# Packing two query blocks into every attention step of a streaming-encoder kernel: five block steps per head group instead of six or seven

### What is the reference?

```python
# A: two score maps of 64 features each, one value of 128
s = einsum(q, k) * 64 ** -0.5 + alibi;  p = softmax(where(visible, s, -1e30))
w = p[0] - lam * p[1];                  o = w @ v          # then an rmsnorm of o
# B: two heads; visible: k_pos <= q_pos; decay from cumulated log-forget values
p = softmax(where(visible, s + cum_q - cum_k, -1e30));      o = p @ v
# C: two heads; visible: the block's own chunks and 8 chunks before (at most 640 keys per block)
p = softmax(where(visible, s + table[clip(q_pos - k_pos)], -1e30)); o = p @ v
```

### What was edited?

`SLOTS` now packs two blocks into each of the first steps. A and B: [7], [6, 0], [5, 1], [4, 2], [3, SAMPLE], that is five block steps where A had seven and B six. C: [7, 2], [6, SAMPLE], [5, 1], [4, 0], [3], five where it had six. Both steps behind them stay, and the 216 dense matmuls are shared out anew: ends at 36, 68, 96, 124, 152, 184, 216 in all three kinds. The second block of a step begins right behind the first one's last tile (`tile(k)`), across the bank boundary where need be. In a packed step a block that crosses column 512 is cut there (`pieces(k)`): 640 keys are now 512 and 128, 768 are 512 and 256, 896 are 512 and 384. No second block crosses a bank in these plans. `banks(k)` gives the banks that a block touches, and `bank_until` now names the last block of the step that shares one. DVE reads a packed block as one run of columns across the banks. Where two dense tiles end in one step, DVE empties the first of them ahead of the turned probabilities, as it did in the three-block step before. In A, `low_keys` moves from step 8 to step 6 (the last one, as before).

```diff
--- before.py
+++ after.py
@@ -31,17 +31,16 @@
 C_BAND = 640
 SAMPLE = 8
 
-SLOTS = {"A": [[7], [6], [5], [4], [3, 2], [1, SAMPLE], [0]],
-         "B": [[7], [6], [5], [4], [3, 2, 0], [1, SAMPLE]],
-         "C": [[7], [6], [5], [4], [3, 2, 0], [1, SAMPLE]]}
-TILE_AT = [0, 4, 7]
+SLOTS = {"A": [[7], [6, 0], [5, 1], [4, 2], [3, SAMPLE]],
+         "B": [[7], [6, 0], [5, 1], [4, 2], [3, SAMPLE]],
+         "C": [[7, 2], [6, SAMPLE], [5, 1], [4, 0], [3]]}
 
 SLOTS_LAST = [[2], [1], [0], [5], [4], [3], [7], [6], [SAMPLE]]
 
 
-SLOT_END = {"A": [28, 56, 82, 106, 132, 156, 174, 194, 216],
-            "B": [28, 56, 82, 106, 146, 172, 194, 216],
-            "C": [26, 50, 74, 98, 146, 170, 194, 216],
+SLOT_END = {"A": [36, 68, 96, 124, 152, 184, 216],
+            "B": [36, 68, 96, 124, 152, 184, 216],
+            "C": [36, 68, 96, 124, 152, 184, 216],
             "last": [0, 14, 30, 46, 63, 85, 107, 129, 150, 171, 192]}
 VALUES_AT = 4
 
@@ -121,11 +120,25 @@
 
     def tile(self, k):
 
-        return TILE_AT[self.spot(k)[1]]
+        return sum(len(key_tiles(self.att, self.order[k1])) for k1 in self.blocks(self.spot(k)[0]) if k1 < k)
+
+    def banks(self, k):
+
+        a = self.tile(k)
+        return set(t // 4 for t in range(a, a + len(key_tiles(self.att, self.order[k]))))
+
+    def pieces(self, k):
+
+        n, a = block_of(self.att, self.order[k])[2], P * self.tile(k)
+        if len(self.blocks(self.spot(k)[0])) == 1:
+            w = n // banks_of(n)
+            return [(b, 0, b * w, w) for b in range(banks_of(n))]
+        ends = [a] + [c for c in (512,) if a < c < a + n] + [a + n]
+        return [(x // 512, x % 512, x - a, y - x) for x, y in zip(ends, ends[1:])]
 
     def bank_until(self, k):
 
-        return max(k1 for k1 in self.blocks(self.spot(k)[0]) if k1 == k or self.tile(k1) // 4 == self.tile(k) // 4)
+        return max(k1 for k1 in self.blocks(self.spot(k)[0]) if self.banks(k1) & self.banks(k))
 
     def column(self, k):
 
@@ -1276,14 +1289,18 @@
 
                             _, _, n, b0 = block_of(kind, sec.order[k])
                             s, o = sec.spot(k)[0], P * sec.tile(k)
-                            q, bank, at = sec.score(k, m), 2 + 2 * m + o // 512, o % 512
+                            q, pieces = sec.score(k, m), sec.pieces(k)
                             dve.wait_ge(sem["ttr"], sec.at(i, "ttr", 2 * k + m))
                             dve.wait_ge(sem["S"], sec.at(i, "S", 2 * sec.bank_until(k) + m + 1))
                             dve.memset(hold[:, :], 0.0)
-                            nb = banks_of(n)
+                            if len(sec.blocks(s)) == 1 and len(pieces) == 2:
+                                out, src, add = (x.rearrange("p (b w) -> p b w", b=2) for x in (
+                                    PR[:, s % 2, m, 0:n], both(m), BIAS[:, 0 if kind == "A" else m, b0:b0 + n]))
+                                src = src[:, :, 0:n // 2]
+                            else:
+                                out, src, add = PR[:, s % 2, m, o:o + n], both(m)[:, o:o + n], BIAS[:, 0 if kind == "A" else m, b0:b0 + n]
                             dve.tensor_tensor_reduce(
-                                out=PR[:, s % 2, m, o:o + n].rearrange("p (b w) -> p b w", b=nb), in0=ps[:, bank:bank + nb, at:at + n // nb],
-                                in1=BIAS[:, 0 if kind == "A" else m, b0:b0 + n].rearrange("p (b w) -> p b w", b=nb), scale=1.0, scalar=3.0e38,
+                                out=out, in0=src, in1=add, scale=1.0, scalar=3.0e38,
                                 op0=ALU.add, op1=ALU.min, accum_out=NM[:, q:q + 1]).then_inc(sem["ttr"], 1)
 
                         def empty_turned(k):
@@ -1394,7 +1411,7 @@
                             for k in sec.blocks(s - 2):
                                 empty_output(k)
                             ended = steps_in(sec.pace, s) if sec.proj else []
-                            if len(sec.blocks(s)) == 3:
+                            if len(ended) == 2 and s < len(sec.slots):
                                 empty_dense(ended.pop(0))
                             if kind != "A":
                                 for k in sec.blocks(s - 1):
@@ -1410,7 +1427,7 @@
                                 dve.tensor_tensor(ct(XL, c, 7), OT[:, t0:t0 + w], ct(XH, c, 7).bitcast(f32), ALU.subtract)\
                                     .then_inc(sem["o7l"], 1)
                             if kind == "A":
-                                if s == 8:
+                                if s == len(sec.slots) + 1:
 
                                     low_keys(sec.at(i, "qkhi", 4))
                                 for k in sec.blocks(s - 2):
@@ -1617,13 +1634,11 @@
 
                         def block_scores(k):
                             q0, k0, n, _ = block_of(kind, sec.order[k])
-                            bank, at = 2 + sec.tile(k) // 4, sec.tile(k) % 4 * P
                             if sec.order[k] == SAMPLE:
                                 pe.wait_ge(sem["pad"], 2 * (sec.layer + 1))
                             half = [slice(0, 64), slice(64, P)]
-                            w = n // banks_of(n)
-                            for b, o in enumerate(range(0, n, w)):
-                                out = [ps[:, bank + 2 * m + b, at:512] for m in range(2)]
+                            for b, at, o, w in sec.pieces(k):
+                                out = [ps[:, 2 + 2 * m + b, at:512] for m in range(2)]
                                 q, keys = slice(q0, q0 + P), slice(k0 + o, k0 + o + w)
                                 for m in range(2):
                                     pe.matmul(out[m][:, 0:w], Qh[half[m], q], Kh[half[m], keys], start=True, stop=False)
```

### What does the profiler show before the change?

How to read it: one execution, slowest core, us unless ns; L and a number is a source line. 1 busy time by engine, 2 the same in 40 slices (tenths; PEclk the granted TensorE clock), 3 DMA queues, 4 the chain that set the end, 5 groups by cost and what they waited for, 6 DMA issues and landing times.

```text
span 2804.8 us, 49008 instructions
## 1 busy us (share of the span) xinstructions
PE 2762.6 (98%) x18736; PEld 2675.3 (95%) x18736; DVE 1407.9 (50%) x3182; ACT 866.7 (31%) x1608; POOL 569.0 (20%) x371
## 2 busy tenths in 40 slices
PE   8999999999999999999999999999999999999997
PEld 8999999899999999999989999988999999999997
DVE  6766666657333333333476666665653333333335
ACT  5444433544111111111443344445522111111113
POOL 1111100452121212212320000005412121212124
PEclk9999999999999999999999999999999999999998
DMA  5411221442111111101141111123411111111113
GB/s 182 146 60 60 72 72 72 141 169 80 53 38 52 37 52 37 52 32 58 72 165 63 62 61 71 61 103 122 167 63 38 53 37 52 37 52 37 52 38 128
DMA packets 59158, 210.45 MB, mean 75 GB/s; under 512 B 7016, under 2 KB 16624, under 8 KB 55840
## 3 DMA queue, kind: packets, MB, share of 16 engines
q1 hardware_dynamic: 55648, 174.64, 17.9%
q0 software_dynamic: 3408, 34.42, 3.0%
HBM read 163.36 MB, written 51.97 MB: 77 GB/s over the span
## 4 chain that ended last, share of the span: by engine, by line
PE 95%; DVE 2%; ACT 1%; issue 1%; POOL 1%; DMA 0%; SPq 0%; DVEq 0%; ACTq 0%; POOLq 0%
PE ps L1533 80%; PE ps L1668 4%; PE ps L1689 4%; PE ps L1629 2%; PE ps L1685 1%; PE ps L1639 1%; PE ps L1641 1%; PE ps L1519 1%; PE ps L1511 0%; PE ps L1651 0%; POOL RB L652 0%; ACT XH L776 0%; DMA XRES<-x_in 0%; POOL XL L699 0%; ACT XH L889 0%
## 5 line engine op out<-in xcount | busy, mean ns | idle before, releaser
L1533 PE MATMUL ps<-XH,WH 128*128 128x384 f32 (+1 forms) x3096 | 1024.5, 331 | 19.1 <-DVE WL L1155 7.7
L1533 PE MATMUL ps<-XH,WL 128*128 128x384 f32 (+1 forms) x3096 | 1022.6, 330 | 0.0
L1533 PE MATMUL ps<-XL,WH 128*128 128x384 f32 (+1 forms) x3096 | 1019.8, 329 | 0.0
L1533 PE MATMUL ps<-U,WH 128*128 128x384 f32 (+1 forms) x3072 | 747.8, 327 | 0.0
L613 POOL TENSOR_TENSOR WL<-WS,WH 128x1024 fp32r<-128x1024 f32 x160 | 384.7, 2406 | 1736.2 <-ACT WH L756 1736.2
L1533 PEld LDWEIGHTS ps<-XH,WH 128*128 128x128 f32 x3096 | 583.7, 189 | 28.8 <-issue 25.9
L1533 PEld LDWEIGHTS ps<-XH,WL 128*128 128x128 f32 x3096 | 583.6, 189 | 10.8 <-issue 10.8
L1533 PEld LDWEIGHTS ps<-XL,WH 128*128 128x128 f32 x3096 | 583.8, 189 | 4.4 <-issue 4.4
L1533 PEld LDWEIGHTS ps<-U,WH 128*128 128x128 f32 x3072 | 540.7, 188 | 0.0
L1533 PE MATMUL ps<-U,WL 128*128 128x384 f32 (+1 forms) x1536 | 501.5, 326 | 0.0
L756 ACT CAST WH<-WS 128x1024 fp32r<-128x1024 f32 x208 | 216.9, 1046 | 651.8 <-PE ps L1533 647.3
(11 more groups left out here) (136 smaller groups left out, 2103.1 us busy)
## 6 DMA issues: line engine op xcount, KB each, us to landing
WS<-w_in SPq DMA_DIRECT2D x209, 512.0 KB, 4.4
k_out<-KT SPq DMA_DIRECT2D x16, 672.0 KB, 3.2
x_scr<-XRES POOLq DMA_DIRECT2D x6, 1536.0 KB, 5.4
v_out<-VT SPq DMA_DIRECT2D x16, 544.0 KB, 5.0
o_scr<-OT SPq DMA_DIRECT2D x14, 544.0 KB, 2.7
XRES<-x_scr POOLq DMA_DIRECT2D x4, 1536.0 KB, 7.4
BIAS<-nc_scr SPq DMA_DIRECT2D x8, 672.0 KB, 4.8
toep_scr<-rel_scr SPq DMA_DIRECT2D x1, 5120.0 KB, 23.3
```

What stands on the lines that cost most here:

```text
L1533: return pe.matmul(bank[:, 0:w], wt, xt, start=m == 0, stop=m == 3 * tiles - 1, skip_group_check=False)
```

### How fast was the old version?

| | |
|---|---|
| median of 3 runs (lowest, highest) | 2805.69 us (2803.76, 2805.88) |
| the profiled execution: its time, and the span of the trace | 2806.59 us, 2804.8 us |
| granted TensorE clock over the span | 0.995 of 2.4 GHz |
| PE busy | 2762.6 us (98%), 18736 matmuls |
| share of PE in the chain that ended last | 95% (DVE 2%, ACT 1%, POOL 1%, issue 1%) |
| DVE / ACT / POOL busy | 1407.9 (50%) / 866.7 (31%) / 569.0 us (20%) |
| one looped group: A, B, C (turn of values to the next) | 60.8, 65.9, 60.7 us |
| the 14 groups with projection | 66 to 508 us and 1461 to 1888 us |

### What was expected?

PE's own list, start to start, was taken as the bound. Terms -6.9 + 4.9 + 7.5 + 0.4 + 0.4 = +6.3 us, taken as +5.5 for shorter first pieces: 2811.2 us from a median of 2805.7, range 2802 to 2818.

### What happened to the run time?

Run time stayed within half a per cent, up by 0.14%.

| | median us (lowest, highest), runs |
|---|---|
| before | 2805.26 (2802.10, 2808.09), 20 |
| after | 2808.34 (2806.73, 2810.93), 20 |

The ratio is 1.0014, with a 95% interval of 1.0008 to 1.0021: 3.1 us more, where +5.5 was the likeliest and -3.7 to +12.3 the range. The interval is 2.2 to 5.9 us, so the direction is real; the size is at most about the 0.2% called no change.

What follows compares the result with a forecast made beforehand.

Steps and rivals of the forecast that it cites:

- interruptions saved: PE's dense stream is left once less per group for scores and outputs: 0.40 in A, 0.53 in B and C, -6.9 us.
- pieces of 512 and 128: 640 keys cut unevenly cost PE 0.14 us more per block, 35 blocks, +4.9 us.
- turn waits in step 1: PE's turn waits for DVE's four score reads: 0.55 us in C, 0.70 in A and B; 7.5 in loops, 0.4 outside.
- values, first C group: In the first C group PE waits longer for ACT's copy of the values, behind two more exponentials: 0.45 us more.
- three group lengths foretold: A group of C some 0.6 us longer, A longer by 0.4, B by 0.3.
- The entry foretold: New in PE's waits: turn waiting for DVE's score read, 12 to 14 times, 0.3 to 0.7 us each.
- Rival 2: Short pieces are hidden and the turn does not wait: -6.9 us remains, 2798.8 us; chance 0.06.
- Rival 1: The turn does not wait, or by 0.2 us only, DVE's reads lacking the 0.20 between: +0.6, 2806.3 us; chance 0.18.
- The upper bound of 6.3 us: Most the 512 and 128 pieces would add on PE, if a 128 piece costs 0.15 like the 320 piece.
- two in A: Bound of the interruption term: A loses two interruptions instead of one, making the saving 8.5 us.
- Later steps, priced at nothing: From step 2 on, outputs cover DVE's reads, and DVE's and ACT's later chains delay PE nowhere: 0 us.
- rival 3: A second wait at dense matmul 168 or step 2's scores: 0.8 us in each of 14 groups, +11, 2822 us; chance 0.12.

Runs made afterwards that it cites:

- turn later: Changed kernel with the turn of step 1 in projected groups behind 22 of 32 products instead of 17: 2804.19 us, 1.0001 of the kernel before.
- cast earlier: Changed kernel with ACT's cast of the first projection weight tile in step 3 instead of step 4: 2807.87 us, 1.0015 of the kernel before.
- small block first: Changed kernel with the small block ahead of the 640-key block in steps 2 and 3 of C: 2808.38 us, one run.
- the last experiment: Everything together: changed kernel, C packed [7], [6, 2], [1, 5], [0, 4], [3, SAMPLE], turn later and cast earlier in all projected groups: 2799.18 us, 0.9983.
- C as before: Changed kernel with C laid out as in the kernel before, A and B packed: 2805.41 us, 1.0005; with turn later and cast earlier in A and B, 0.9984.
- one count: Changed kernel with DVE waiting for the scores of both maps before it reads the first: 2810.57 us, one run.
- outputs apart: Changed kernel with output matmuls of steps 2, 3 and 4 behind the step's third product instead of right behind the scores: 2816.09 us, one run.
- the pieces alone: Kernel before with the 35 blocks of 640 keys in projected groups cut 512 and 128 instead of 320 and 320: 2808.89 us, 1.0015.

### Why was the prediction right, and where its terms were off?

| term, us over all groups | forecast | measured | from |
|---|---|---|---|
| interruptions saved | -6.9 | -6.6 | the rest: what the groups grew by, less the other rows |
| pieces of 512 and 128 | +4.9, less 0.8 | +3.3 | cut in the kernel before |
| turn waits in step 1 | +7.9 | +4.0 | turn later |
| values, first C group | +0.4 | +0.6 | rows |
| output's turn waits, A | 0 | +1.6 | cast earlier |
| sum | +5.5 | +2.9 | |

The 2.9 us are the 14 groups' growth from the first scores on (870.49 to 874.90, 4.4 us), less 1.55 us for a half-clock stretch in the first C group (64.89 against 63.11 in the kernel with the small block first, which had none there and is 0.23 shorter). Whether that stretch is chance or comes with the change is open (last section); the medians' 3.1, of an interval of 2.2 to 5.9, can't decide between 2.9 and 4.4.

That the time fell inside the range is in part luck. The turn's waits were put 3.9 us too high and the pieces 0.8; a wait of 1.6 us that the prediction had at nothing made up for part of it. Of the three group lengths foretold, only C's has the right sign.

**The bound and the new wait: right.** The entry foretold, `turn` waiting for DVE's score read, stood at step 1 of every looped group, and moving the turn removes it. The idle time there was smaller than the 0.3 to 0.7 us foretold: 0.14 to 0.22 in A and B, 0.07 in C. Rival 2 is out: the wait and the pieces both cost. Rival 1 had the right reason (reads at 0.05) for half of them only, so the time came out between it and the forecast.

**The size of the turn's wait: off by half.** The failed step is "in a loop a read thus takes its duration and 0.20 more to the next one". It was read off blocks that share no bank, whose reads all have counts of their own, and carried over to packed steps, whose two blocks share one. The prediction had noted that the gap was missing after a fourth read and did not ask why: there, in the step of blocks 3, 2 and 0, the last two share a bank (reads of 0.29 us begin at 415.13 and 415.46 in the kernel before), which is the same case. With two gaps of 0.15 less, its own sum gives 0.25 in C and 0.40 in A and B; moving the turn gave 0.19, 0.39 and 0.41.

**The pieces: right sign, 0.105 instead of 0.14 in C**, as the first of the three pairs of 128 columns is followed by the next at 0.05 and not at 0.11 (1594.41 to 1594.46 in step 1 above). The 0.02 to 0.05 allowed for that was about right. The upper bound of 6.3 us is miscounted: three pieces at 0.147 in place of 0.11 make 3 x (0.235 + 0.147) - 6 x 0.147 = 0.26 a block, 9.2 us in all. The measured 3.3 lies under both.

**Interruptions: right in sum, wrong in the split.** A was said to lose one, "taking outputs alone at the 0.40 of the whole". Outputs alone cost 0.01 there, so the two steps saved had both been paid: A saves 0.9 a group (60.77 to 59.96 with both waits gone, and 0.09 more for the cut), not 0.40; "two in A" was the prediction's own bound. B saves 0.48 (65.95 to 65.51, and 0.04 for the cut). C saves 0.24 in the change's layout (0.37 less 0.42 and 0.19) and 0.40 in the last experiment's (0.30 and 0.105), not 0.53. Two errors of opposite sign gave 6.6 for 6.9, which is luck; the 6.6 itself is what the other rows leave over. Why C saves less in one layout than in the other wasn't taken apart; SAMPLE's place and the share of steps with both kinds differ.

**A cover that was priced with the wrong neighbour.** "Later steps, priced at nothing" followed DVE's chain to `empty_dense(5)`, where it had 0.7 us of margin, and that held: no dense matmul waits there. But in A `empty_output` stands behind `empty_dense` on DVE, and PE needs it in the same step. It is rival 3's chain with another victim: 0.4 us in four groups, not 0.8 in fourteen.

**Values in the first C group.** The copy comes 1.2 us later, close to the 1.1 forecast: from DVE's first read to PE's restart it was 3.44 us (1466.17 to 1469.61) and is 4.63 (1463.05 to 1467.68). But of PE's 0.66 us of extra work, counted as cover, over half only fills an older wait, which the prediction had not looked at. It is in the trace of before, at the first dense matmul of step 0, and gone after:

```profile
1463.06 0.41 PE L1533 MATMUL ps<-XH,WH 128*128 128x384 f32 x1 [0.39 <-DVE WL L1140]
```

So this wait is 0.94 longer, that one 0.39 shorter, and 0.6 us net was lost.

### What carries over to other kernels?

When an engine is 98% busy, price a change in its own list start to start, and then follow each other engine's queue to every instruction of the step that the bound engine needs, not only to the nearest one. Where two waits are gone a neutral change may be a gain: the packing of A and B, even as the change had it, gains 0.8 and 0.4 us a group once a transpose is moved by five matmuls and a cast by one step (0.9984 with C as before). Judge changes of a few tenths of a microsecond by the length of a loop's round, which repeats to 0.03 us, and not by the whole, which doesn't to 3.

### What did the hardware show that was not expected?

**TensorE's clock drops at different places in runs of the same code.** Windows of PE, PEld, DVE, ACT, POOL, clock, DMA; the changed kernel first, then the one with the earlier cast, whose code is the same here.

```profile
1428.50:1432.50 4.00, 3.44 (x20) 3.29 (x21) 3.97 (x5) 0.00 (x0) 0.00 (x0) 1.00 0.92 359
1468.50:1472.50 4.00, 4.00 (x21) 3.33 (x21) 0.51 (x2) 0.00 (x0) 0.00 (x0) 0.57 0.01 3
```

```profile
1431.00:1435.00 4.00, 4.00 (x17) 3.66 (x17) 3.45 (x4) 0.00 (x0) 0.00 (x0) 0.62 0.60 255
1459.00:1463.00 4.00, 2.96 (x21) 2.51 (x22) 3.79 (x5) 0.52 (x1) 0.00 (x0) 0.79 0.47 189
1463.00:1467.00 4.00, 4.00 (x23) 3.90 (x22) 3.71 (x14) 1.45 (x3) 0.00 (x0) 0.78 1.01 310
1467.00:1471.00 4.00, 3.46 (x21) 3.17 (x20) 3.54 (x11) 2.17 (x8) 0.00 (x0) 1.00 0.63 242
```

Inside and between the groups, each stretch of some 3 us at 1.2 instead of 2.4 GHz comes with or behind a PE wait of 1.6 to 2.3 us, but not each such wait has one: in the changed kernel it is missing behind the wait of 2.34 us that ends at 1429.06, and comes at 1468.7, behind the wait of 2.09 for the values. Each costs some 1.6 us where PE is busy (1.5 to 1.7 by the stretches of otherwise equal code). In the kernel with the earlier cast it fell ahead of that wait, which swallowed it (0.54 us of wait left), and the first C group took 62.37 us instead of 64.89. The stretch took 951.5 us where it held no such drop, 952.9 to 953.3 with one and 954.3 to 955.8 with two or three; all but 0.25 us of that is the clock.

The first C group's +2.8 us are 1.2 of waits and matmuls and 1.55 of clock, and it is not shown that the clock's part is chance. Six traces have a wait of 2.1 us for the values; in five of them (the changed kernel twice, the turn later, one count, outputs apart) the clock drops 0.6 to 1.3 us behind it, in the sixth (the small block first) it stays:

```profile
1471.50:1475.50 4.00, 4.00 (x32) 3.44 (x31) 1.18 (x4) 0.00 (x0) 0.00 (x0) 1.00 0.01 4
```

In the four traces with a wait of 1.12 to 1.15 us there (before, the pieces alone, C as before, everything together) it never drops. So the second block in step 0 may well bring the drop along by making that wait longer; then the price of the change is nearer 4.4 us than 2.9.

**A wait's cost on DVE depends on whether its count is new.** In the loops here a second count worked out between two waits leaves DVE idle for 0.15 us (reads at 0.20 instead of 0.05); where the count repeats there is none.

**Leaving the stream of dense matmuls costs A nearly nothing, and B and C 0.20 us.** Outputs on 128 x 128 tiles, as in A: 0.01 us for one more departure; outputs on halves of 64 columns, as in B and C: 0.20. That the shape makes the difference fits the rows but was not tested apart from the groups' other differences.
